# A zero product of 129 columns inside the second and third weight tile of twelve stages

**Trace summary.** One profiled execution on the slowest core, in us unless ns is written; L12 is line 12 of the kernel. 1 busy time (PEld: TensorE's weight loads), 2 busy tenths in 40 slices (PEclk: granted clock), 3 DMA queues, 4 the chain that ended last, 5 costly groups with the idle time before them and its releaser, 6 DMA issues.

```text
span 4070.5 us, 73504 instructions
## 1 busy us (share of the span) xinstructions
PE 3896.7 (96%) x30344; PEld 3623.0 (89%) x30344; DVE 2419.1 (59%) x3404; ACT 1675.2 (41%) x2349; POOL 804.2 (20%) x595
## 2 busy tenths in 40 slices
PE   6999999899999988999999999999999999989997
PEld 6777678899999978999999999999899997778887
DVE  5999977643677677555555555543333333657556
ACT  4223345644355576333344334432222223243674
POOL 4878764044300000000000000000000002213223
PEclk9999999999999999999999999999999999999999
DMA  5877774354455544555555455532523223214323
GB/s 213 307 302 281 300 278 142 123 195 166 176 186 186 186 132 146 186 185 186 215 216 206 176 206 185 186 124 94 166 101 103 103 85 130 97 63 145 114 105 134
DMA packets 142741, 695.06 MB, mean 171 GB/s; under 512 B 44384, under 2 KB 54752, under 8 KB 62816
## 3 DMA queue, kind: packets, MB, share of 16 engines
q1 hardware_dynamic: 89952, 641.77, 43.7%
q10 hardware_dynamic: 52608, 50.74, 3.8%
HBM read 672.54 MB, written 19.92 MB: 170 GB/s over the span
## 4 chain that ended last, share of the span: by engine, by line
PE 78%; DVE 14%; issue 3%; ACT 3%; DMA 1%; POOL 1%; ACTq 0%; DVEq 0%; SPq 0%; POOLq 0%
PE banks L422 50%; PE banks L2250 17%; DVE w_lo L400 2%; DVE pq L1356 1%; DVE banks L1346 1%; PE banks L2161 1%; PE banks L2318 1%; PE banks L2421 1%; DVE banks L1333 1%; PE banks L2487 1%; PE banks L2462 1%; DVE rq L1392 1%; ACT gw L739 1%; PE banks L2337 1%; DMA heads_d<-stg 1%
## 5 line engine op out<-in xcount | busy, mean ns | idle before, releaser
L422 PE MATMUL banks<-h_hi,w_hi 128*128 128x256 f32 (+1 forms) x6176 | 1651.6, 289 | 53.6 <-DVE w_lo L400 15.7
L422 PE MATMUL banks<-h_hi,w_lo 128*128 128x256 f32 (+1 forms) x6176 | 1627.7, 285 | 0.0
L422 PE MATMUL banks<-h_lo,w_hi 128*128 128x256 f32 (+1 forms) x6176 | 1627.4, 285 | 0.0
L392 ACT CAST w_hi<-ring 128x1024 fp32r<-128x1024 f32 x986 | 985.6, 1049 | 1061.6 <-PE banks L2250 454.1
L400 DVE TENSOR_TENSOR w_lo<-ring,w_hi 128x1024 fp32r<-128x1024 f32 x810 | 1007.3, 1276 | 538.9 <-ACT w_hi L392 535.3
L422 PEld LDWEIGHTS banks<-h_hi,w_hi 128*128 128x128 f32 x6176 | 1117.0, 190 | 114.7 <-issue 85.2
L422 PEld LDWEIGHTS banks<-h_hi,w_lo 128*128 128x128 f32 x6176 | 1112.4, 190 | 13.2 <-issue 0.5
L422 PEld LDWEIGHTS banks<-h_lo,w_hi 128*128 128x128 f32 x6176 | 1109.8, 189 | 11.7
L400 POOL TENSOR_TENSOR w_lo<-ring,w_hi 128x1024 fp32r<-128x1024 f32 x176 | 445.5, 2535 | 1620.3 <-ACT w_hi L392 1618.7
L2250 PE MATMUL banks<-wp_hi,w_hi 128*128 128x256 f32 x2048 | 576.4, 281 | 5.4 <-DVE wp_lo L1629 5.1
L2250 PE MATMUL banks<-wp_hi,w_lo 128*128 128x256 f32 x2048 | 576.1, 281 | 0.0
(11 more groups left out here) (388 smaller groups left out, 4316.7 us busy)
## 6 DMA issues: line engine op xcount, KB each, us to landing
ring<-in_stream_dram SPq DMA_DIRECT2D x555, 1024.0 KB, 4.8
spare<-in_stream_dram SPq DMA_DIRECT2D x30, 1024.0 KB, 5.7
cst<-in_stream_dram SPq DMA_DIRECT2D x23, 1024.0 KB, 5.8
g_in<-g_out ACTq DMA_DIRECT2D x8, 1024.0 KB, 6.7
g_out<-stage ACTq DMA_DIRECT2D x31, 256.0 KB, 2.6
heads_d<-stg ACTq DMA_DIRECT2D x4, 1024.0 KB, 8.8
hb<-heads_d ACTq DMA_DIRECT2D x8, 512.0 KB, 3.9
X<-in_x_in_dram SPq DMA_DIRECT2D x2, 1024.0 KB, 7.2
```

The lines of the kernel that those rows point to most:

```text
L392: act.copy(w_hi[:, t.par, s], weights(t.slot)[:, s]).then_inc(hi_done, 1)
L422: m = pe.matmul(bank(b, e - a, a), w[:, t.par, k], x(k)[:, a:e], start=first and a == 0, stop=last and e == n, skip_group_check=e - a < n)
```

**Old kernel.**

| what | value |
|---|---|
| time, median of 3 runs | 4033.06 us (4020.36 to 4033.31) |
| profiled execution, its span | 4070.5 us |
| TensorE matmul busy | 3896.7 us, 96%, 30,344 instructions |
| TensorE weight load busy | 3623.0 us, 89% |
| VectorE busy | 2419.1 us, 59% |
| ScalarE busy | 1675.2 us, 41% |
| chain that ended last, by engine | PE 78%, DVE 14%, ACT 3%, DMA 1% |

**Task.**

```python
# first block, T = 256 tokens, D = 2048, all float32
y_a    = windowed_gqa(q, k, v, sink) @ w_attn_o           # stage attno
merged = sigmoid(gate_a) * y_a + sigmoid(gate_b) * y_b
x      = x + merged @ w_out                               # wout
h      = rms_norm(x, ffn_norm_g)
q      = h @ w_query                                      # wq, then keys and top 16 of each head
act    = gelu(u_sel @ h)      # experts' inner products:    down0, down1
x      = x + (gate * act) @ v_sel                         # up0, up1
# second block, 256 tokens beside 256 context tokens
layer 0: p = h @ a_w_in   # lat, agate, conv ; y = (concat(conv, attn) * silu(gate)) @ a_w_out   # aout
layer 1: p = h @ c_w_in   # k1, v1, q1, attn1 ; y = (attn * silu(gate)) @ c_w_out                # cout
after each layer: x = post_norm(x, gate * y)
```

**Change tried.** A tensor of zeros, 128 x 128, is placed in SBUF and set once. `realign` multiplies it, as stationary operand and in plain float32, with the first 129 columns of the constants, and adds the product (zero) onto the open sum of the bank. It is called ahead of block 3 of the marked tiles: the second and third of most stages, the third and fourth of the two `up` stages, one or three tiles in a few. The first four tiles of `down0` and `down1` are taken out of their loops so that they can be marked. In `aout` the 512-column matmuls become two of 256 columns. The scratch area of the DMA descriptors is made smaller to give room to the zeros.

```diff
+REALIGN = 129
+        zeros = place("zeros", [P, P], F32, Dd + 128 * K)
-        def dense(pe, t, xh, xl, n=T, b=None, before={}, width=None):
+        def realign(pe, b):
+
+            pe.matmul(bank(b, REALIGN), zeros[:], cst[:, 0:REALIGN], start=False, stop=False, skip_group_check=True)
+
+        def dense(pe, t, xh, xl, n=T, b=None, before={}, width=None, anew=False):
...
             for k in range(BLK):
                 if k in before:
                     before[k]()
+                if anew and k == 3:
+                    realign(pe, b)
...
+            dve.memset(zeros[:], 0.0)
...
+# attno, wout, wq, lat: anew=j in (1, 2); agate: anew=j == 1; k1: anew=j == 2
...
-            with pe.Fori(0, 15, 1) as i:
+            for j in range(4):
+                dense(pe, Tile("down0", j), xh1, xl1, anew=j in (1, 2))
+            with pe.Fori(0, 14, 1) as i:
                 for j in range(4):
-                    dense(pe, Tile("down0", j, i, 4), xh1, xl1)
+                    dense(pe, Tile("down0", j, i, 4, skip=4), xh1, xl1)
...
-                dense(pe, Tile("down0", j), xh1, xl1)
+                dense(pe, Tile("down0", j), xh1, xl1, anew=j in (60, 61))
...
                     for k in range(BLK):
+                        if anew and k == 3:
+                            realign(pe, 0)
...
                 for j in range(4):
-                    tile(j, None, 0)
+                    tile(j, None, 0, anew=j >= 2)
...
-            with pe.Fori(0, 16, 1) as i:
+            for j in range(4):
+                dense(pe, Tile("down1", j), xh1, xl1, anew=j in (1, 2))
+            with pe.Fori(0, 15, 1) as i:
                 for j in range(4):
-                    dense(pe, Tile("down1", j, i, 4), xh1, xl1)
+                    dense(pe, Tile("down1", j, i, 4, skip=4), xh1, xl1)
...
                 for j in range(16):
-                    dense(pe, Tile(name, j), xh, xl, n,
+                    dense(pe, Tile(name, j), xh, xl, n, width=T, anew=j in (1, 2, 5),
...
-    nc = bacc.Bacc("TRN2", target_bir_lowering=False, num_devices=1)
+    nc = bacc.Bacc("TRN2", target_bir_lowering=False, num_devices=1, dynamic_dma_scratch_size=1024)
```

More of the change, by code:

```diff
@@ L2177, in _ @@
             for j in range(KC):
-                dense(pe, Tile("attno", j), xh1, xl1, before={4 * n: o_wait(n + 1) for n in range(4)} if j == 0 else {})
+                dense(pe, Tile("attno", j), xh1, xl1, before={4 * n: o_wait(n + 1) for n in range(4)} if j == 0 else {},
+                      anew=j in (1, 2))
             def wout_sum(j):
@@ L2186, in _ @@
                 dense(pe, Tile("wout", j), xm_hi, xm_lo,
-                      before={4 * n: m_wait(4 * n + 4) for n in range(4)} if j == 0 else {})
+                      before={4 * n: m_wait(4 * n + 4) for n in range(4)} if j == 0 else {}, anew=j in (1, 2))
                 if j >= 2:
@@ L2203, in _ @@
             for j in range(16):
-                dense(pe, Tile("wq", j), xh1, xl1, before={} if j else h_waits(1))
+                dense(pe, Tile("wq", j), xh1, xl1, before={} if j else h_waits(1), anew=j in (1, 2))
                 if j == 0:
@@ L2241, in up_pe, with tile @@
                     pe.wait_ge(acc_free[a % 4], a // 4 + 1)
-                def tile(j, i, skip):
+                def tile(j, i, skip, anew=False):
                     first, last = skip == 0, skip == 60
@@ L2297, in _ @@
                 dense(pe, t, xh2, xl2, N2, width=T,
-                      before={2 * b: lat_wait(b) for b in range(8)} if j == 0 else {4: lambda: lat_sum(7)} if j == 8 else {})
+                      before={2 * b: lat_wait(b) for b in range(8)} if j == 0 else {4: lambda: lat_sum(7)} if j == 8 else {}, anew=j in (1, 2))
                 if 0 < j < 8:
@@ L2302, in _ @@
             for j in range(8):
-                dense(pe, Tile("agate", j), xh2, xl2, N2, width=T, before={} if j else {3: rope_swap})
+                dense(pe, Tile("agate", j), xh2, xl2, N2, width=T, before={} if j else {3: rope_swap}, anew=j == 1)
             pe.wait_ge(S("ll_done"), 4)
@@ L2410, in _ @@
             for j in range(2, 4):
-                dense(pe, Tile("k1", j), xh2, xl2, N2, width=T)
+                dense(pe, Tile("k1", j), xh2, xl2, N2, width=T, anew=j == 2)
             def v1_tile(j):
```

**Predicted.** TensorE was taken to set the time, with VectorE and ScalarE keeping ahead. The terms gave 4033 - 51 - 4 + 7 = 3985 us; as a long stage may stay slow, 3992 us was predicted, range 3968 to 4038 us.

**Outcome.** The kernel needs nearly the same time, 0.41% less.

The changed kernel takes 4010.55 us (median of 8 runs, 4007.19 to 4017.23), the kernel before beside it 4027.26 us (8 runs, 4016.73 to 4039.03). The ratio is 0.9959, 95% interval 0.9945 to 0.9974. The profiled execution of the changed kernel is one of its timed runs (4007.19 us) and has a span of 4005.4 us, 1.8 us less than its timed value. The profile of the kernel before had a span of 4070.5 us. So the two profiles differ by 65.1 us, and the medians by 16.7 us.

What follows compares the result with a forecast made beforehand.

Steps and rivals of the forecast that it cites:

- the split of aout: In aout, the split of its 512 columns: perhaps 4 us gained.
- two paces with the same shapes: In down0 and down1: identical matmuls settle at 113.3 or 117.6 ns and keep that pace for hundreds of microseconds.
- an odd length: Early in each stage: an inserted product of odd length is a disturbance expected to leave the pipe at the fast pace.
- an alignment between weight loads and matmuls: On TensorE: how the forecast read the two paces, as a state that a disturbance can change; no size of its own.
- the price of the products: Over all stages: 26 inserted products at about 0.26 us each, 7 us in all.
- 4033 - 51: Most of down0, all of up0, down1, up1: 11,800 matmuls gain 4.3 ns each, 51 us, taken from 4033 us.
- which stages were fast: Stages taken as running fast today: wq, lat, agate and the conv loop; throwing them slow costs some 20 us.
- The slow matmuls of the four long stages: Most of down0, all of up0, down1 and up1: about 11,800 matmuls at the slow pace.
- The counter-case: Product leaves the pace or slows wq, lat, agate, conv loop: about 4058 us; slower by over 0.5% had chance 0.09.
- The way to the other side: Product leaves pace unchanged or slows fast stages: 7 us plus some 20 us, about 4058 us; chance 0.09 of over 0.5% slower.

**Why the forecast of 3992 us was right in the mechanism and too large in the gain.**

**The main cause of the measured outcome.** A stream of matmuls of 256 columns goes at one of two paces on TensorE, 113.3 or 117.8 ns from start to start, at the same granted clock. Which one a stage takes is drawn anew in each execution. The changed kernel's time fell because fewer matmuls go at the slow pace: 2,185 in its profile against 6,202 in an ordinary execution of the kernel before, which at 4.5 ns each is 18 us. The products enforce this: in the four profiles with products of 129 columns, these met the slow pace 18 times and ended it each time (eight times a product of 128 columns had just caused it), and met the fast pace 72 times and kept it. With the whole change except the split of aout the kernel took 4015.2 us against 4033.0 us before (ratio 0.995, 0.9927 to 0.9974), and the split came to 4.8 us on top (4010.4 us). How much of the gain is the products' own isn't settled; see below.

**Right: two paces with the same shapes, and an inserted product sets the fast one.** Where the slow pace was met at the second up stage, the starts went from 117.8 to 113.5 ns at the product, and stayed at 113.3 ns to the end of the stage. The forecast spoke of an odd length. Only 128 and 129 columns were run, so that it is the oddness isn't shown, nor is its reading as an alignment between weight loads and matmuls.

**Right: the price of the products.** 0.26 us each and 7 us in all were forecast. With a product met at the fast pace between them, two matmuls that are two steps apart start 0.453 us apart in place of 0.227 us, so it costs 0.226 us, and 26 cost 5.9 us.

**Right: the split of aout.** 4 us were forecast, and 3.9 us were seen between the two profiles, the three products of this stage included. This holds at the fast pace only: split alone, in an execution in which aout drew the slow pace, the stretch from its first matmul to the third tile of the next stage took 231.6 us against 230 us unsplit.

**Wrong, and the step that failed: 4033 - 51.** The 51 us of slow pace were read from an execution with a span of 4070.5 us and subtracted from a median of other executions, 4033 us. That execution was an unlucky draw: of 83 timed runs of the kernel before only one came near (4070.6 us), and their mean is 4030.6 us. The same kernel profiled again had 6,202 slow matmuls in place of 16,339, in a run of 4035.5 us. Of these, some 2,200 to 2,600 remain in kernels with the products (most in the conv and last attention stages, where nothing was added). So an ordinary execution has about (6,202 - 2,185) x 4.5 ns = 18 us to give back, not 51 us. With 3.9 us from aout, its three products included, and 5.2 us for the other 23, the sum is 17 us; 16.7 us were measured. That it comes out so close is partly luck, as it takes one execution for the ordinary one. The profile gave the sign: its span was 37 us above the slowest of the three timed runs (4033.3 us), and its 51 us of slow pace were the likeliest place for such a difference.

**Wrong: which stages were fast.** The counter-case took wq (the query product ahead of the experts) for fast. The starts show 719 of its 768 matmuls at the slow pace, and its windows of 20 us hold 172 or 173 matmuls as those of the slow down stage do. The slow matmuls of the four long stages were counted about right, 11,692 by the starts against 11,800. But the three stages ahead of the experts (attno, wout and wq) were slow as well. Within its own execution the forecast was thus too small: 14,154 matmuls changed their pace, and the spans differ by 65.1 us.

**The way to the other side.** The forecast had a product that throws a fast stage to the slow pace, at 4058 us (its terms, 4033 + 7 + 20, give 4060 us). With 129 columns this never happened; with 128 columns it happened 15 times in 26, and that kernel took 4027.5 us, the same as the kernel before (0.9999, 0.9981 to 1.0016).

**What stays open.** Why the paces exist and what draws them isn't shown. An idle time may swap the pace: in down0 of the first profile the slow pace ended within six matmuls behind a gap of 0.56 us from start to start. A new stage often begins with another pace than the last one had.

It also stays open how much of the gain is the products' own. Without the products but with everything else the kernel took 4014.3 us (0.9964, 0.9947 to 0.998), so that by leaving them out they are worth only 4 us, little beside a scatter of 21 us in 12 runs. The 18 us by which the kernel with the products and without the split lies below the kernel before hold the rest of the change too. Of this rest, the tiles out of their loops showed no gain when run alone (0.9997, 0.9968 to 1.0027), with the second down stage slow throughout, and the split is worth some 5 us by the traces (4017.9 us alone, 0.9981, 0.9955 to 1.0007). The zeros in SBUF and the smaller scratch area of the DMA descriptors were never run alone. That such a shift of the layout makes the stages draw the fast pace more often is a rival that no run here rules out; it would explain why the run without products gained more than the split's 5 us.

The profiles give an estimate of what the products catch. If each slow pace that a product met would have lasted to the end of its stage, they saved 2,967 x 4.5 ns = 13 us in the first profile of the changed kernel, 8,826 x 4.5 ns = 40 us in the second, and 5 us in that without the split. That is 19 us on average, less 6 us for the products themselves, but from three executions only. Both can be true: where the rest of the change has left few slow stages the products add little, and with them in place it hardly matters what a stage draws. The gap between the first two tiles of conv, between 6.3 and 15.8 us by execution, is a second draw that the products don't touch.

**What to carry to other kernels.**

When one program's runs scatter by a per cent, compare the profiled execution's time with the timed ones before taking a cost from its trace: what is seen there belongs to that execution, and a gain has to be subtracted from its span and not from the median. In a long stream of equal matmuls, look at the distance of the starts and not at busy shares; if two distances turn up at one granted clock, the pace may be a state that can be set. Here one short product of 129 columns early in a stage costs 0.23 us and, in a stage of 3,072 matmuls that starts slow, is worth 13 us. Try the length on its own: one column fewer turned "set" into "swap". And run each side effect of a change alone, down to a shifted layout, where each execution draws its pace.

**What the runs showed of the hardware.**

- The pace of pairs of a weight load and a matmul with 256 columns has two stable values, 113.3 and 117.8 ns, at a granted clock of 1.00. The slow one was held for about 1,000 us from up0 to up1 of the first profile, across the short pauses between the stages.
- Between matmuls of 256 columns, a plain float32 product of 128 columns swapped the two in 37 of 37 cases; one of 129 columns led to 113.3 ns in 90 of 90. This fits wq, where two products of 128 columns stand behind each tile and the pace stays what it was, 117.8 ns in one execution (719 of 768 matmuls) and 113.3 ns in another (all but 24).
- Matmuls of 512 columns took 233.3 ns from start to start on average (single steps between 229 and 236 ns, in three executions), two of 256 columns 226.7 ns at the fast pace and 235.6 ns at the slow one.
- The change narrows the scatter more than it lowers the median: 20 timed runs of the changed kernel span 4005.3 to 4017.2 us, 83 of the kernel before 4009.3 to 4070.6 us.
